# Gates and projection of the first branch between the value slots of the sample attention, and a 64-token tile on two column groups

### What is the reference?

```python
aq, af, ai, ag, bq, bk, bv, ga, gb = jnp.split(h @ w_in[l], splits, axis=-1)
oa, st = _hgrn2_branch(aq, af, ai, ag, lb, hgrn_norm[l], s0)     # A
ob = attention over own keys, and for samples over 2048 cached ones  # B
y = (sigmoid(ga) * (oa @ w_proj_a[l]) + sigmoid(gb) * (ob @ w_proj_b[l])) @ w_out[l]
x = x + m[2] * y
# then RMSNorm, router, 32 experts, final RMSNorm
```

### What does the change do?

The gates and projection of branch A become 16 units (a column block and a half of the tokens each), one behind the products of each value slot. Their weights go to buffers of their own, 512 KB of gate columns for each block and 2 MB of `w_proj_a`, and are issued between the page loads. ScalarE forms the sigmoid and VectorE the product into `gated`; the stage behind the attention keeps branch B alone, with its banks alternating. In the input and the output projection the 64-token tile is multiplied as two halves of 256 columns on two column groups, and is read out in two halves.

```diff
+        gated = part(arena, AG, KD, T)
+        pa_w = part(arena, BQ + 2560, 4, D)
+        ga_w = [[part(arena, at, 4, P) for at in two] for two in ((XR, XR + 512), (BQ + 2048, BQ + 6656))]
...
-        plan += [("pa",), ("pb",), ("in", 7), ("in", 9), ("in", 8), ("in", 10), ("out", 0), ("out", 1)]
+        plan += [("pb",), ("in", 9), ("in", 10), ("out", 0), ("out", 1)]
...
+            def gate_a_weights(m):
+                if m >= 2:
+                    sp.wait_ge(ga_mm, 2 * m - 2)
+                w = weights(w_in[0][:, 3584 + m * P:3584 + (m + 1) * P])
+                for k in range(2):
+                    sp.dma_start(ga_w[m % 2][k], w[:, 4 * k:4 * k + 4, :]).then_inc(ga_in[m % 2], 16)
+            gate_weights_before = {("v", 0, 0): (0, 1), ("v", 1, 0): (2, 3), ("v", 2, 0): (4, 5), ("v", 3, 2): (6,), ("pb",): (7,)}
             for what, slot, f, n in loads[2:]:
...
+                if what == ("v", 0, 0):
+                    sp.wait_ge(ob_r, PT_)
+                    sp.wait_ge(kv_out, 16 * (2 * (PT_ + NSEQ) + 1))
+                    sp.dma_start(pa_w, weights(w_proj_a[0])).then_inc(pa_in, 16)
+                for m in gate_weights_before.get(what, ()):
+                    gate_a_weights(m)
                 if n:
                     sp.wait_ge(used[slot], n)
...
-                act.activation(dst, ps[in_bank[u]][0:rr, 0:cc], fn).then_inc(in_ev, 1)
+                if rr == NSMP:
+                    for j in range(2):
+                        ins = act.activation(dst[:, 256 * j:256 * j + 256], ps[in_bank[u]][64 * j:64 * j + rr, 0:256], fn)
+                    ins.then_inc(in_ev, 1)
+                else:
+                    act.activation(dst, ps[in_bank[u]][0:rr, 0:cc], fn).then_inc(in_ev, 1)
...
+            def gate_sigmoid(u):
+                act.wait_ge(ga_mm, u + 1)
+                act.activation(gated[:, u // 2, HALVES[u % 2]], ps[2 * (u % 2)][:, 0:T // 2], ACT.Sigmoid).then_inc(ga_s, 1)
...
+                    elif v == PT_:
+                        for j in range(2):
+                            ins = MM(ps[in_bank[u]][64 * j:64 * j + NSMP, 0:256], hT[:, k, SEQ:T], w[:, k, 256 * j:256 * j + 256],
+                                     start=(k == 0), stop=(k == KD - 1))
...
+            def free_banks(units):
+                pe.wait_ge(ga_s, units)
+                pe.wait_ge(pa_d, units)
+
+            def gate_a(u):
+                m, cols, c = u // 2, HALVES[u % 2], u % 4
+                if c < 2:
+                    pe.wait_ge(sTA, 2 * (u // 4) + c + 1)
+                    pe.wait_ge(sTD, 2 * (u // 4) + c + 1)
+                else:
+                    free_banks(u - 1)
+                pe.wait_ge(ga_in[m % 2], 32 * (m // 2 + 1))
+                pe.wait_ge(pa_in, 16)
+                for k in range(KD):
+                    ins = MM(ps[2 * (c % 2)][:, 0:T // 2], ga_w[m % 2][k // 4][:, k % 4, :], hT[:, k, cols],
+                             start=(k == 0), stop=(k == KD - 1))
+                ins.then_inc(ga_mm, 1)
+                for k in range(4):
+                    ins = MM(ps[2 * (c % 2) + 1][:, 0:T // 2], pa_w[:, k, m * P:(m + 1) * P], oaT[:, k, cols],
+                             start=(k == 0), stop=(k == 3))
+                ins.then_inc(pa_mm, 1)
+
             def turn_keys(p, c):
+                if c == 0 and p >= 2:
+                    free_banks(4 * (p - 1))
...
             def value_phase(p):
...
+                if p == 3:
+                    free_banks(12)
...
                     ins.then_inc(used[slot], 1)
+                    if c < 3:
+                        gate_a(4 * p + c)
...
                 ins.then_inc(spv, 1)
+                gate_a(4 * p + 3)
...
             for m in range(KD):
-                for k_, c in ((0, 7 + m // 4), (1, 9 + m // 4)):
-                    slot, f, _u = where[("in", c)]
...
+                slot, f, _u = where[("in", 9 + m // 4)]
...
+            def gate_branch(u):
+                x = gated[:, u // 2, HALVES[u % 2]]
+                v.wait_ge(ga_s, u + 1)
+                v.wait_ge(pa_mm, u + 1)
+                TT(x, x, ps[2 * (u % 2) + 1][:, 0:T // 2], ALU.mult).then_inc(pa_d, 1)
...
+                    gate_branch(4 * p)
+                    gate_branch(4 * p + 1)
+                    if p == 2:
                         norm_probs(3)
                     if p == 3:
                         take_folded(2, ps[4])
+                    gate_branch(4 * p + 2)
...
-                TT(merged[:, m, :], sig[2 * (m % 2)], sig[2 * (m % 2) + 1], ALU.add).then_inc(mg_r, 1)
+                TT(merged[:, m, :], gated[:, m, :], x, ALU.add).then_inc(mg_r, 1)
```

More of the change, by code:

```diff
@@ L231, in bass_hybrid_step @@
             plan += [(kind, p, c) for c in range(4)]
-        plan += [("pa",), ("pb",), ("in", 7), ("in", 9), ("in", 8), ("in", 10), ("out", 0), ("out", 1)]
-        slots = list(HEAD_SLOTS) + [TURNS[n % 4] for n in range(len(plan) - len(HEAD) - 8)]
-        slots += [TURNS[n] for n in (0, 1, 2, 3, 2, 3, 0, 1)]
+        plan += [("pb",), ("in", 9), ("in", 10), ("out", 0), ("out", 1)]
+        slots = list(HEAD_SLOTS) + [TURNS[n % 4] for n in range(len(plan) - len(HEAD) - 5)]
+        slots += [TURNS[n] for n in (0, 1, 2, 3, 1)]
         filled, taken = [0] * 6, [0] * 6
@@ L288, in bass_hybrid_step @@
         sn_t, clamped = S_("snew_ready", "page_numbers_clamped")
+        pa_in, ga_mm, ga_s, pa_mm, pa_d = S_(
+            "proj_a_in", "gate_a_done", "gate_a_sigmoid", "branch_a_done", "branch_a_gated")
+        ga_in = [sem(f"gate_a_weights{i}") for i in range(2)]
         h_a, mod_r = S_("hT_prompt_ready", "modulation_and_f_ready")
@@ L406, in _ @@
                     sp.dma_start(slot_view(slot, 8, 512), src).then_inc(fill[slot], 16)
-                elif what[0] in ("pa", "pb"):
-                    src = weights((w_proj_a if what[0] == "pa" else w_proj_b)[0])
+                elif what[0] == "pb":
+                    src = weights(w_proj_b[0])
                     sp.dma_start(slot_view(slot, 4, D), src).then_inc(fill[slot], 16)
@@ L522, in _ @@
             g.dma_start(arena[:, AG + 4608:AG + 4608 + ATTN[1] - ATTN[0]], consts[:, ATTN[0]:ATTN[1]]).then_inc(attn_in, 16)
-            g.memset(arena[:, XR:XR + 1024], 0.0).then_inc(zeroed, 1)
             g.wait_ge(ob_r, PT_)
@@ L537, in _ @@
             for t in range(NT):
-                g.dma_start(res[0:rows(t), t, :], src_x(t)).then_inc(xin2, 16)
+                g.dma_start(xr[0:rows(t), t, :], src_x(t)).then_inc(xin2, 16)
             g.wait_ge(kv_out, 16 * (2 * (PT_ + NSEQ) + 1))
@@ L785, in _ @@
                                        ACT.Copy).then_inc(sTA, 1)
+                    gate_sigmoid(4 * p)
+                    gate_sigmoid(4 * p + 1)
                     if p == 2:
                         exps(3, 0, NBLK)
+                    gate_sigmoid(4 * p + 2)
                     act.wait_ge(spv, p + 1)
@@ L792, in _ @@
                         .then_inc(accA, 1)
+                    gate_sigmoid(4 * p + 3)
             for m in range(KD):
@@ L797, in _ @@
                     act.wait_ge(mg_r, m - 1)
-                for k in range(2):
-                    for cols, bank in zip(HALVES, (ps[k], ps[4 + k])):
-                        ins = act.activation(sig[2 * (m % 2) + k][:, cols], bank[:, 0:T // 2], ACT.Sigmoid)
+                for cols, bank in zip(HALVES, (ps[m % 2], ps[4 + m % 2])):
+                    ins = act.activation(sig[m % 2][:, cols], bank[:, 0:T // 2], ACT.Sigmoid)
                 ins.then_inc(g_r, 1)
@@ L1209, in _ @@
             pe.wait_ge(kv_out, 16 * (2 * (PT_ + NSEQ) + 1))
+            free_banks(16)
             for m in range(KD):
-                if m:
-                    pe.wait_ge(g_r, m)
-                for k_, c in ((0, 7 + m // 4), (1, 9 + m // 4)):
-                    slot, f, _u = where[("in", c)]
[L1215 to L1238, removed]
+                if m >= 2:
+                    pe.wait_ge(g_r, m - 1)
+                    pe.wait_ge(mg_r, m - 1)
@@ new lines, in _ @@
+                slot, f, _u = where[("in", 9 + m // 4)]
+                pe.wait_ge(fill[slot], f)
+                w = slot_view(slot, 8, 512)
+                for cols, bank in zip(HALVES, (ps[m % 2], ps[4 + m % 2])):
+                    for k in range(KD):
+                        ins = MM(bank[:, 0:T // 2], w[:, k, (m % 4) * P:(m % 4 + 1) * P], hT[:, k, cols],
+                                 start=(k == 0), stop=(k == KD - 1))
+                ins.then_inc(g_mm, 1)
+                if m % 4 == 3:
+                    pe.wait_ge(g_mm, m + 1)
+                    pe.sem_inc(used[slot], 1)
@@ L1239, in _ @@
+                slot, f, _u = where[("pb",)]
+                pe.wait_ge(fill[slot], f)
+                w = slot_view(slot, 4, D)
+                for cols, bank in zip(HALVES, (ps[2 + m % 2], ps[6 + m % 2])):
+                    for k in range(4):
```

(26 more changed lines are left out.)

### What did one profiled run look like?

The page is one execution under the profiler, slowest core; times in us unless marked ns, Lnnn a source line. Parts: engine busy times, 40 slices in busy tenths (PEclk is TensorE's granted clock), DMA queues, the critical chain, the costliest instruction groups (busy, mean ns, idle before and its releaser), DMA issues.

```text
span 1710.4 us, 39013 instructions
## 1 busy us (share of the span) xinstructions
PE 1489.0 (87%) x16145; PEld 961.0 (56%) x16145; DVE 489.7 (29%) x1087; ACT 367.8 (22%) x905; POOL 267.0 (16%) x356
## 2 busy tenths in 40 slices
PE   3999999987977876399998985899999999999980
PEld 2775555554666655277774464555555555555550
DVE  1104655643755444001111226111111111111115
ACT  2212225333336334000001112111111111111113
POOL 0000224612030000200000000222222222222220
PEclk8899999975899998699999966899999999999995
DMA  9664111132058999902002071599999999999944
GB/s 341 237 243 148 49 50 50 50 99 61 1 129 288 341 334 303 305 0 70 30 0 98 1 280 71 188 366 382 367 366 351 367 379 377 379 369 372 372 152 178
DMA packets 181776, 365.33 MB, mean 214 GB/s; under 512 B 13691, under 2 KB 46701, under 8 KB 181110
## 3 DMA queue, kind: packets, MB, share of 16 engines
q1 hardware_dynamic: 168390, 340.05, 55.7%
q0 software_dynamic: 13296, 24.05, 4.8%
HBM read 358.51 MB, written 22.41 MB: 223 GB/s over the span
## 4 chain that ended last, share of the span: by engine, by line
PE 78%; DVE 5%; DMA 5%; SPq 5%; issue 3%; ACT 2%; DVEq 1%; ACTq 0%; POOL 0%; POOLq 0%; PEldq 0%
PE bank L1337 20%; PE bank L1360 10%; PE bank L948 10%; PE bank L1219 7%; PE bank L1269 4%; PE bank L945 4%; PE bank L1236 4%; SPq L362 3%; PE bank L1346 2%; DMA arena<-in_w_in_dram 2%; PE bank L980 2%; PE bank L1122 2%; DMA arena<-in_w_ada_dram 1%; PE bank L1319 1%; PE bank L903 1%
## 5 line engine op out<-in xcount | busy, mean ns | idle before, releaser
L1337 PE MATMUL bank<-arena 128*32 128x256 f32 x6336 | 357.2, 381 | 1.3 <-DVE arena L1939 0.8
L1337 PEld LDWEIGHTS bank<-arena 128*32 128x32 f32 x6336 | 203.7, 110 | 138.6 <-issue 9.8
L1360 PE MATMUL bank<-arena 128*32 128x256 f32 x3168 | 184.6, 381 | 0.0
L948 PE MATMUL bank<-arena 128*128 128x512 f32 (+1 forms) x400 | 176.4, 595 | 0.0
L1948 DVE COPY arena<-bank 128x256 f32<-128x256 f32 x99 | 42.0, 425 | 416.3 <-PE bank L1337 416.3
L1219 PE MATMUL bank<-arena 128*128 128x288 f32 x512 | 128.1, 412 | 21.2 <-DMA arena<-in_w_in_dram 21.2
L576 POOL DMA_INDIRECT y_rows<-arena,cur_s x99 | 98.1, 991 | 280.7 <-ACT arena L844 166.4
L1360 PEld LDWEIGHTS bank<-arena 128*32 128x32 f32 x3168 | 96.0, 110 | 66.1 <-issue 5.5
L1219 PEld LDWEIGHTS bank<-arena 128*128 128x128 f32 x512 | 98.9, 193 | 49.0 <-issue 21.3
L948 PEld LDWEIGHTS bank<-arena 128*128 128x128 f32 (+1 forms) x400 | 69.9, 179 | 89.1 <-issue 88.4
L838 ACT ACTIVATE arena<-bank 128x128 f32<-128x128 f32 x99 | 27.4, 277 | 350.7 <-PE bank L1346 350.7
(11 more groups left out here) (325 smaller groups left out, 1689.2 us busy)
## 6 DMA issues: line engine op xcount, KB each, us to landing
arena<-in_w_gate_dram SPq DMA_DIRECT2D x33, 2048.0 KB
arena<-in_w_up_dram SPq DMA_DIRECT2D x33, 2048.0 KB
arena<-in_w_down_dram SPq DMA_DIRECT2D x33, 2048.0 KB, 16.8
arena<-in_cache_k_dram SPq DMA_DIRECT2D x128, 256.0 KB, 3.8
arena<-in_cache_v_dram SPq DMA_DIRECT2D x128, 256.0 KB, 4.6
arena<-in_w_ada_dram SPq DMA_DIRECT2D x12, 2048.0 KB, 19.5
arena<-in_w_in_dram SPq DMA_DIRECT2D x11, 2048.0 KB, 13.5
out_dram<-arena POOLq DMA_DIRECT2D x8, 512.0 KB, 3.4
```

The costliest lines, as they stand in the source:

```text
L948: ins = MM(ps[in_bank[u]][0:rows(v), :], hT[:, k, v * P:v * P + rows(v)], w[:, k, :], start=(k == 0), stop=(k == KD - 1))
L1337: ins = MM(ps[2 + q % 2][ROWS * m:ROWS * m + ROWS, 0:256], xgT[par][:, k, ROWS * q:ROWS * q + ROWS], w[:, k, 256 * (m % 2):256 * (m % 2) + ...
L1360: ins = MM(ps[6 + q % 2][ROWS * m:ROWS * m + ROWS, 0:256], hid[q][:, c, ROWS * half:ROWS * half + ROWS], w[:, 2 * half + c, DQ * m:DQ * m ...
```

### What were the times without the change?

| what | before |
|---|---|
| runs, median (lowest to highest) | 1716.66 us (1715.72 to 1717.36) |
| profiled execution; its span | 1712.27 us; 1710.4 us |
| busy: TensorE, VectorE, ScalarE, GpSimd | 1489.0, 489.7, 367.8, 267.0 us |
| input projection, 140 to 340 us | TensorE idle at most 0.33 us in any 20 us |
| sample attention, 496 to 699 us | DMA 279 to 369 GB/s in each 20 us from 500 on |
| granted TensorE clock, 500 to 560, then 600 to 700 us | 1.00; 0.83 to 0.93 |
| TensorE idle, 700 to 720 us | 20 us |
| products of the four slots of v0 | 7.11 us |
| gates and projections | 720 to 910 us |
| output projection; its wait for weights | 920 to 990 us; 2.7 us |

### What happened to the run time?

The edit saved 4.6% of the run time.

| what | before | after |
|---|---|---|
| runs, median (lowest to highest) | 1716.19 us (1708.74 to 1717.36) | 1634.93 us (1634.70 to 1637.09) |
| ratio, 95% interval | 1 | 0.9538 (0.951 to 0.9566) |
| profiled execution; its span | 1712.27 us; 1710.4 us | 1637.09 us; 1635.3 us |
| TensorE busy, share of the span | 1489.0 us (87%) | 1457.9 us (89%) |
| first turn of keys to first matmul of the gate stage | 495.67 to 720.09: 224.4 us | 481.00 to 753.26: 272.3 us |

The kernel became faster by 4.6%. The two profiled executions differ by 75.1 us: -14.7 ahead of the attention, +47.8 to the gate stage, -96.0 in it, -3.2 behind it, -8.6 in the output projection, -0.4 in the rest.

The account below looks back on a forecast made before the run. TensorE was taken to carry the chain through gates and projections behind the attention. Terms 40 + 8 + 24.6 + 2.7 - 3 = 72 us; 75 was taken off: 1716.7 - 75 = 1642 us, between 1622 and 1668.

Parts of the forecast that it names:

- the move is worth its waits: In and right behind the sample attention: units moved between value slots cover 40.3 us of TensorE waits, a gain of 40 us.
- pages stop setting the pace: In the attention: 2 MB of pages take about 6.3 us, a value slot's products with a unit about 8 us.
- The clock term: In the attention: TensorE, waiting less, should hold full clock where the table shows 0.83 to 0.93; 8 us gained.
- The 64-token tile: Input and output projections: two halves of 256 columns side by side take half of 35.2 and 13.9 us, saving 24.6 us.
- all of the input projection's gain lies on the path: Input projection: TensorE has almost no idle time there, so the tile's 17.6 us should count in full.
- The bank hand-overs: Counted against the change, place not named: hand-overs of banks cost 3 us.
- the wait for the output weights: Wait for the output projection's weights: it goes away, 2.7 us gained.
- The strongest way to a slower kernel: Attention: later slot releases stop the page stream, 16 loads of 6.3 us no longer overlap; +101 us, about 1743; slower 0.05.

### Why was the prediction right?

The main cause: TensorE carried the kernel's chain through and behind the sample attention but waited there, for pages, probabilities and the next weights. Half of the gate work now runs in those waits: TensorE's idle time from the first turn of keys to the gate stage fell from 72.6 to 31.8 us. The stage behind the attention became 96.0 us shorter (190.2 to 94.2), and the stretch ahead of it only 47.8 us longer (224.4 to 272.3). With this move alone the kernel took 1656.6 us against 1712.4 for the kernel before on the same chip. The tile on two column groups gave the rest; with the tile alone the kernel took 1692.3 us.

- That the move is worth its waits (forecast 40.3 us of waits and 8 us of clock, measured 48.2, the 96.0 less the 47.8 us): right. Gone are the 21.2 us wait for gate weights, 7.2 of the 7.9 us wait for probabilities, 7.2 us for values and 6.9 us for keys. The forecast had 4.0 us for the keys, because the rows it read begin at 600 us and a second wait, of 4.3 us, lies ahead of them. That the units' place does it was shown: with the same units in a row behind the attention, their first weights loaded as early, the waits inside came back (14.2 us for values, 6.2 for keys, 8.1 for one phase's probabilities) and the kernel took 1666.3 us, 31 us more than the change.
- That pages stop setting the pace: right. A slot with its unit took 7.9 us, forecast 8; the transfer queue, hardly held up for a slot before, waited for value products nine times. The forecast set 6.3 us for 2 MB at 333 GB/s against it, a rate from within the range of its table; over the whole attention the kernel before shows 312 GB/s, which is 6.7 us and leads to the same answer.
- The clock term, 8 us: right in kind and about right in size. The granted clock over the attention rose from 0.92 to 0.99. The same turns of keys took 62.6 instead of 66.3 us and those of probabilities 8.4 instead of 11.5; the first group of gates behind the attention had taken 18.35 us where a later one takes 15.52. That is 9.6 us. Against it stand an estimated 4.5 us for the change between value products and units, which the forecast did not have: a slot with its unit took 7.88 us, a unit in an unbroken row 5.82 and the products of a slot alone 1.78, 0.28 us less, for 16 slots. In the 21.6 us wait behind the attention, with TensorE idle, the clock stood at 0.50, the 1.2 GHz level. The Trainium skill ("TensorE: Matmul & The Clock Gate", section "HAM oscillation — how this bites in real kernels") has waits for DMA between bursts of matmuls as a cause of lost clock; the trace agrees, 0.50 in that wait and 0.87 in the 20 us behind it.
- The 64-token tile (17.6 + 7.0 us forecast): measured 16.4 + 6.8 us of busy time. With both halves on one column group it took 35.4 and 14.0 us and the kernel 1657.3, so the gain comes from running side by side. The Trainium skill ("TensorEngine Tiling (Array Packing)", "Theoretical Speedup") gives up to 2x where a small dimension is at most 64; the trace shows 35.2 / 18.8 = 1.87 and 13.9 / 7.1 = 1.96. The output projection as a whole became 8.6 us shorter; the other 1.8 us lie in its 128-token tiles, whose matmuls took 592 instead of 608 ns, at a granted clock of 1.00 instead of 0.98.
- That all of the input projection's gain lies on the path: nearly. Of the 16.4 us, 14.7 arrived at the start of the attention; where the other 1.7 went stays open (TensorE's idle time ahead of the attention was the same, 65.5 and 65.9 us). In the kernel with the tile alone the attention then gave 3.9 us back, with its waits for values up from 7.2 to 14.5 us.
- The bank hand-overs (3 us against it) and the wait for the output weights (2.7 us for it): about right. Two gaps of 0.7 us before the keys, one of 0.7 us before the last value phase and two new waits of 0.9 us for ScalarE's copies of keys make 3.8 us, and they are already inside the 48.2; which of them are hand-overs of banks is not shown. The wait for the output weights is gone, and the stretch that held it became 3.2 us shorter.
- The strongest way to a slower kernel, a page stream stopped by later releases (+101 us): did not come. The queue waited for slots, but the ring had the next pages there in time: TensorE waited for none.

The forecast took 75 us off, 3 more than its terms give, and had no row for these 3. The profiled executions differ by 75.1 us: 48.2 for the move with its hand-overs (forecast 45), 14.7 and 8.6 for the two projections (17.6 and 7.0), 3.2 ahead of the output projection (2.7) and 0.4 elsewhere. That the two sums agree so closely is luck: the move and the output projection came out higher, the input projection lower. The 7 us between the forecast 1642 and the measured 1634.9 are not a term of the sum. The forecast was taken from 1716.7 us and the profiled execution of the kernel before took 1712.3; that of the kernel after took 1637.1, 2.2 above its median. The kernel before varies from 1708.7 to 1718.3 us between runs.

### What carries over to other kernels?

Before moving work forward, add up the waits of the engine that carries the chain, in the stage that receives it and at its end: the gain is that sum and the clock lost in the waits, not the length of the moved work, less what each switch to the moved work costs (here an estimated 0.3 us a slot). Place the work in small units where the waits are; a row of units behind the stage, with its first weights loaded as early, filled only the wait at the end. A speed-up in front of a stage that waits for memory can be taken back in part there: 3.9 of 14.9 us in the kernel with the tile alone, in one execution of each kernel.

### What did the runs show of the hardware?

- Two 64-wide column groups do not quite halve the time of float32 matmuls of 256 columns: 1.87 times as fast in the input projection, where single units of the tile stand between other work, 1.96 in the output projection, where two follow each other.
- Splitting one matmul of 512 columns into two of 256 on the same 64 columns cost 0.2 us in 35.2, with its weights loaded twice.
- Putting 128x128 matmuls between products on 32-column groups had a small price without any idle time. A slot with its unit took 7.9 us; a unit in an unbroken row took 5.82 us (4.04 instead of 4.15 for its gate matmuls) and the products of a slot, four in a row, 7.11 / 4 = 1.78 us. The difference, an estimate, is about 0.3 us a slot and 4.5 us for the 16 slots. What part of it is the change of shape itself is not shown.
